# Token-major gates and products for a core's own tokens, and earlier places for two weight loads, in an encoder block on 8 cores

**Trace summary.** How to read it: one execution, slowest core, us unless ns; L and a number is a source line. 1 busy time by engine, 2 the same in 40 slices (tenths; PEclk the granted TensorE clock), 3 DMA queues, 4 the chain that set the end, 5 groups by cost and what they waited for, 6 DMA issues and landing times.

```text
span 565.3 us, 7189 instructions; the slowest of 8 cores (564.2 to 565.3 us)
## 1 busy us (share of the span) xinstructions
PE 556.7 (98%) x3105; PEld 436.2 (77%) x3105; DVE 234.4 (41%) x278; ACT 172.0 (30%) x220; POOL 19.7 (3%) x30
## 2 busy tenths in 40 slices
PE   8999999999999999999999999999999999899997
PEld 7888888888888888888888888876975667766664
DVE  3857444523342642632343437768752232221111
ACT  3745322411222322411032033444673530320021
POOL 0000000000000000000000000010005410000000
PEclk9999999999999999999999999999999999999999
DMA  8968322322422332231154533439979999999993
GB/s 242 321 214 238 135 75 86 139 74 75 142 82 74 108 116 75 80 144 56 57 174 129 180 104 119 150 111 289 333 263 312 309 326 339 348 339 341 343 320 122
DMA packets 16878, 105.79 MB, mean 187 GB/s; under 512 B 2128, under 2 KB 2768, under 8 KB 5328
## 3 DMA queue, kind: packets, MB, share of 16 engines
q1 hardware_dynamic: 16128, 104.41, 55.2%
q10 hardware_dynamic: 720, 0.94, 0.5%
HBM read 105.08 MB, written 0.26 MB: 186 GB/s over the span
## 4 chain that ended last, share of the span: by engine, by line
PE 96%; DVE 1%; DMA 1%; issue 1%; ACT 0%; SPq 0%; DVEq 0%
PE ps_b L1403 18%; PE ps_a L390 7%; PE ps_a L391 7%; PE ps_a L392 7%; PE ps_b L390 6%; PE ps_b L391 6%; PE ps_b L392 6%; PE ps_d L391 4%; PE ps_c L391 4%; PE ps_c L390 4%; PE ps_d L390 4%; PE ps_c L392 4%; PE ps_d L392 4%; PE ps_d L1427 1%; PE ps_a L1526 1%; PE ps_a L1656 1%
## 5 line engine op out<-in xcount | busy, mean ns | idle before, releaser
L542 ACT ACTIVATE w_hi<-raw 128x2048 fp32r<-128x2048 f32 (+1 forms) x33 | 61.1, 1857 | 73.8 <-PE ps_c L392 35.8
L871 DVE TENSOR_TENSOR w_lo<-raw,w_hi 128x2048 fp32r<-128x2048 f32 (+1 forms) x33 | 73.2, 2217 | 1.5 <-ACT w_hi L542 1.3
L390 PE MATMUL ps_a<-x_parts,w_hi 128*128 128x512 f32 x160 | 62.6, 392 | 0.0
L392 PE MATMUL ps_a<-x_parts,w_lo 128*128 128x512 f32 x160 | 62.3, 389 | 0.0
L391 PE MATMUL ps_a<-x_parts,w_hi 128*128 128x512 f32 x160 | 62.3, 389 | 0.0
L390 PE MATMUL ps_b<-x_parts,w_hi 128*128 128x512 f32 x144 | 56.0, 389 | 0.0
L391 PE MATMUL ps_b<-x_parts,w_hi 128*128 128x512 f32 x144 | 56.0, 389 | 0.0
L392 PE MATMUL ps_b<-x_parts,w_lo 128*128 128x512 f32 x144 | 56.0, 389 | 0.0
L1403 PE MATMUL ps_b<-raw,scaled 128*64 128x256 f32 (+1 forms) x448 | 49.9, 375 | 0.0
L1403 PEld LDWEIGHTS ps_b<-raw,scaled 128*64 128x64 f32 x448 | 30.6, 137 | 15.1 <-issue 2.1
L871 DVE TENSOR_TENSOR up_t<-ps_b,row_factor 128x1024 f32<-128x1024 f32 x10 | 12.2, 1223 | 67.2 <-PE ps_b L392 67.2
(11 more groups left out here) (255 smaller groups left out, 836.4 us busy)
## 6 DMA issues: line engine op xcount, KB each, us to landing
raw<-stream SPq DMA_DIRECT2D x89, 1024.0 KB, 10.6
raw<-stream SPq DMA_DIRECT2D x4, 768.0 KB, 5.7
first_raw<-stream SPq DMA_DIRECT2D x3, 768.0 KB, 13.0
h<-xT SPq DMA_DIRECT2D x3, 512.0 KB, 13.3
mem<-memT SPq DMA_DIRECT2D x1, 1024.0 KB, 10.9
raw<-stream SPq DMA_DIRECT2D x2, 512.0 KB, 33.6
h<-xT SPq DMA_DIRECT2D x2, 256.0 KB, 4.6
first_raw<-stream SPq DMA_DIRECT2D x1, 384.0 KB, 7.6
```

What stands on the lines that cost most here:

```text
L390: nc.tensor.matmul(out, a[0], b[0], start=start, stop=False)
L392: return nc.tensor.matmul(out, a[1], b[0], start=False, stop=stop)
L542: return nc.scalar.activation(out, in_, ACT.Copy, scale=scale)
L871: return nc.vector.tensor_tensor(out, a, b, op)
```

**Starting point.**

- time, median of 3 (lowest to highest): 567.64 us (567.36 to 588.53)
- profiled execution, its own time: 567.32 us
- its span, slowest core (all cores): 565.3 us (564.2 to 565.3)
- granted TensorE clock: 0.997 to 1.0 on all cores
- PE, DVE, ACT, POOL busy: 98%, 41%, 30%, 3% of the span
- chain that ended last: PE 96%, DVE 1%, DMA 1%, issue 1%
- bytes read from HBM: 105.08 MB

**Reference program.**

```python
h = x + 0.5 * swiglu(rmsnorm(x, g_ffn1), w1_gate, w1_up, w1_down)          # D_FF = 2816
q, k, v, f, gate_f, gate_a = split(rmsnorm(h, g_mix) @ w_in)
y_f = real(fft2(f over positions and 128 channels, 4 groups)) @ w_fourier_branch
y_a = gqa_axial_attention(q, k, v) @ w_attn_branch      # 16 query heads, 4 key heads, head_dim 64
h = h + (sigmoid(gate_f) * y_f + sigmoid(gate_a) * y_a) @ w_out
h = h + memory_cross_attention(rmsnorm(h), rmsnorm(mem), w_cq, w_ck, w_cv, w_co)   # 256 rows, 4 heads
h = h + 0.5 * swiglu(rmsnorm(h, g_ffn2), w2_gate, w2_up, w2_down)
out = rmsnorm(h, g_final)
```

**Change tried.**

- The gates, the Fourier product and the attention product stay tokens x columns: ACT writes the gate banks straight to `gate_f` and `gate_a`, DVE multiplies the product's bank by the gate (`gated`), adds, and only the merged result is turned (`turn_merged`). The turns of gf, ga and yf are gone.
- In the second feed-forward the columns are ordered so that one unit has up on the lower partitions and gate on the upper, the next the other way round; ACT writes silu(gate) onto the partitions of up in `unit_sb`, DVE multiplies, and one turn (`turn_ff`) serves two units.
- Two chunks of the stream go at F + 8 and F + 16 (KiB) of the dead feed-forward tile as soon as the k chunk is used; `kq`, `p_turned` and `v_rows` move, and the place at 24 is taken out of the ring from k on and comes back later.
- The first piece of q1 is ahead of three waits; the last two k tiles of the memory's second half of values come after the turns of the softmax rows, the first half of values has a bank of its own, and the products with the values run half by half.
- The norm sums of the own tokens (`own_stat`) are made as two matmuls of 64 output partitions in place of one of 128.

```diff
-        if c not in JOINED.values() and not (c >= FIRST["k"] and b in TURNED_PLACES):
+        if c not in JOINED.values() and not (c >= FIRST["k"] and b in (KQ_PLACE, *TURNED_PLACES)):
             free.append((b, c))
-SLOT, BEFORE = places(RING, {FIRST["k"] - 1: 1, FIRST["q0"] + 1: 1, FIRST["q1"] + 1: 1, FIRST["f1"]: 1, FIRST["yf0"]: 3, FIRST["ya0"] + 1: 1, FIRST["ya1"]: 1,
-                             FIRST["ck0"]: 1, FIRST["cv"]: 2, FIRST["ffn2_1"]: 2, FIRST["ffn2_8"] + 1: 1})
+SLOT, BEFORE = places(RING, {FIRST["k"] - 1: 1, FIRST["q0"] + 1: 1, FIRST["q1"] + 1: 1, FIRST["f1"]: 2, FIRST["yf0"]: 4, FIRST["ya1"]: 1,
+                             FIRST["ya1"] + 1: 1, FIRST["out"]: 1, FIRST["cv"]: 2, FIRST["ffn2_1"]: 1, FIRST["ffn2_8"] + 1: 1})
...
-        kq = at("kq", [P, 3, TOKENS], F)
+        kq = at("kq", [P, 3, TOKENS], 24)
...
-        p_turned = at("p_turned", [P, TOKEN_TILES, 2, 2, OWN], F)
+        p_turned = at("p_turned", [P, TOKEN_TILES, 2, 2, OWN], 24)
...
-        raw_kib = [16, 24, 32, F + 32, F + 40, 40, 48, 56, F + 24, hi_kib[2], hi_kib[3], hi_kib[0], X, X + 8,
-                   X + 16, hi_kib[1], 8, F + 32, 0, F + 8, F, F + 16, F + 40]
+        raw_kib = [16, 24, 32, F + 32, F + 40, 40, 48, 56, F + 24, hi_kib[2], hi_kib[3], F + 8, F + 16, X, X + 8,
+                   hi_kib[0], X + 16, hi_kib[1], 8, F + 32, 0, 24, F, F + 40]
...
-            ("chunk_used", HI_LAST[3] + 1), ("chunk_used", FIRST["k"] + 1), ("v_features", 1), ("v_features", 2),
-            ("v_features", 3), V_USED, ("h_turned", D_TILES), ("zt_full", 2), ("scores", N_HEADS // 2),
+            ("chunk_used", HI_LAST[3] + 1), ("chunk_used", FIRST["k"]), ("chunk_used", FIRST["k"]), ("v_features", 1),
+            ("v_features", 2), ("roped", 2), ("v_features", 3), V_USED, ("h_turned", D_TILES), ("zt_full", 2),
             ("scores", N_HEADS // 2), ("pv", N_KV), ("pv", N_KV), ("chunk_used", FIRST["cv"] + 1))))
...
+            def gated(u, n, gate, sigmoids, out):
+
+                dve.wait_ge(S["chunk_used"], LAST_CHUNK[u] + 1)
+                dve.wait_ge(S["sigmoid"], sigmoids)
+                tt(out, unit_bank(u), gate[:, n, :], ALU.mult).then_inc(S["unit_out"], 1)
...
             def own_silu(j):
...
-                nc.scalar.activation(silu_own[j % 2][:, :, :],
-                                     turned_bank(u)[:, 0:2 * OWN].rearrange("p (m t) -> p m t", t=OWN), ACT.Silu)\
-                    .then_inc(S["silu2"], 1)
+                nc.scalar.activation(unit_sb[j // 2 % 2][up_rows, :], unit_bank(u)[gate_rows, :], ACT.Silu,
+                                     scale=own_factor[gate_rows, n:n + 1]).then_inc(S["silu2"], 1)
...
             def own_ff(j):
...
-                tt(ff_own[:, 2 * j:2 * j + 2, :], turned_bank(u)[:, 2 * OWN:].rearrange("p (m t) -> p m t", t=OWN),
-                   silu_own[j % 2][:, :, :], ALU.mult).then_inc(S["ff2"], 1)
+                nc.vector.scalar_tensor_tensor(both[rows, :], unit_bank(u)[rows, :], own_factor[rows, n:n + 1],
+                                               both[rows, :], ALU.mult, ALU.mult).then_inc(S["unit_out"], 1)
...
+            def turn_merged(n):
+                turn(f"ya{n}", unit_sb[n][:, :], S["merged"], n + 1)
+
+            def turn_ff(i):
+
+                turn(f"ffn2_{i}", unit_sb[i % 2][:, :], S["unit_out"], min(U[f"ffn2_{2 * i}"] + 2, U["down2_0"]))
...
+            piece(U["q1"], 0)
             pe.wait_ge(S["n_neg_half"], 2)
             pe.wait_ge(S["token_factor_out"], 1)
             pe.wait_ge(S["own_factor_out"], 2)
-            piece(U["q1"], 0)
...
-            unit(U["gf1"], between=lambda: combine(U["gf0"]))
+            unit(U["gf1"])
...
-            combine(U["gf1"])
...
-            combine(U["ga0"])
...
-            combine(U["ga1"])
...
-            combine(U["yf0"])
...
-                    last = nc.tensor.matmul(bank, both_halves[:, :],
-                                            own_sums[:, 2 * n + half:2 * n + half + 1].to_broadcast([P, 2]),
-                                            start=half == 0, stop=half == 1)
+                    for rows in (LOW, HIGH):
+                        last = nc.tensor.matmul(bank[rows, :], both_halves[:, rows], sums, start=half == 0, stop=half == 1)
...
-            unit(U["ya0"], [("o_out", g + 1, 2 * g) for g in range(N_KV)], between=lambda: combine(U["yf1"]))
-            unit(U["ya1"], between=lambda: combine(U["ya0"]))
+            unit(U["ya0"], [("o_out", g + 1, 2 * g) for g in range(N_KV)])
+            unit(U["ya1"], between=lambda: turn_merged(0))
...
-            memory_values(1, range(D_TILES))
+            memory_values(1, range(D_TILES - LATE))
             for t in range(2):
                 pe.wait_ge(S["c_scaled"], t + 1)
...
             last.then_inc(S["c_turned"], 1)
+            memory_values(1, range(D_TILES - LATE, D_TILES))
             pe.wait_ge(S["c_pt"], 1)
-            pe.wait_ge(S["memory_v"], 2)
-            for i in range(N_CROSS):
-                t, s = i // 2, slice((i % 2) * OWN, (i % 2 + 1) * OWN)
-                for k in range(2):
+            for k in range(2):
+                pe.wait_ge(S["memory_v"], k + 1)
+                for i in range(N_CROSS):
+                    t, s = i // 2, slice((i % 2) * OWN, (i % 2 + 1) * OWN)
...
+                elif j % 2 == 0:
+                    unit(u, between=lambda: turn_ff(j // 2 - 1))
                 else:
-                    unit(u, between=lambda: combine(u - 1))
-            u = U["down2_0"]
-            unit(u, [("ff2", j + 1, 2 * j) for j in range(FF_PAIRS)], between=lambda: combine(u - 1))
+                    unit(u)
+            unit(U["down2_0"], [("taken", TURN[f"ffn2_{i}"] + 1, 4 * i) for i in range(FF_TURNS)],
+                 between=lambda: turn_ff(FF_TURNS - 1))
```

More of the change, by code:

```diff
@@ L125 @@
 UNIT = {tag: u for u, (tag, _, _) in enumerate(UNITS)}
+FF_TURNS = (FF_PAIRS + 1) // 2
+TURNS = ["q0", "q1", "ya0", "ya1", "out0", "out1", "cq", "co0", "co1"] + [f"ffn2_{i}" for i in range(FF_TURNS)]
+TURN = {tag: n for n, tag in enumerate(TURNS)}
 JOINED = {FIRST["ck1"]: FIRST["ck0"], FIRST["co1"]: FIRST["co0"], FIRST["down2_1"]: FIRST["down2_1"] - 1}
@@ L134 @@
 RING = 8
+KQ_PLACE = 1
 TURNED_PLACES = 3, 4
@@ L190, in encoder_block @@
         row_factor = at("row_factor", [P, TOKENS], 96)
-        gate_f = at("gate_f", [P, D_TILES, OWN], 96)
+        gate_f = at("gate_f", [P, 2, COLS], 96)
         square_sum = at("square_sum", [P, TOKENS], 98)
@@ L223, in encoder_block @@
         ff = at("ff", [P, max(PART_TILES), 2, TOKENS], F, F32R)
-        kq = at("kq", [P, 3, TOKENS], F)
-        head_a = at("head_a", [P, 3, TOKENS], F + 6)
+        kq = at("kq", [P, 3, TOKENS], 24)
+        head_a = at("head_a", [P, 3, TOKENS], 64)
         head_b = at("head_b", [P, 3, TOKENS], T)
         head_c = at("head_c", [P, 3, TOKENS], T + 6)
[L228 to L231, removed]
+        partner = at("partner", [P, 2, TOKENS], F)
+        rope_cos = at("rope_cos", [P, TOKENS], F + 4)
+        rope_sin = at("rope_sin", [P, TOKENS], F + 6)
+        v_rows = at("v_rows", [P, TOKEN_TILES, N_KV, HEAD_DIM], F)
         h_turned = at("h_turned", [P, D_TILES, TOKEN_TILES, P], F + 32)
@@ L235, in encoder_block @@
         k_both = at("k_both", [P, 2, 2, TOKENS], 0, F32R)
-        q_hi = at("q_hi", [P, D_TILES, 2, OWN], F + 12, F32R)
+        q_hi = at("q_hi", [P, D_TILES, 2, OWN], F + 4, F32R)
         q_lo = at("q_lo", [P, D_TILES, 2, OWN], T, F32R)
@@ L254, in encoder_block @@
         mem_newton = at("mem_newton", [P, MEM_LEN], T + 11)
-        gate_a = at("gate_a", [P, D_TILES, OWN], X + 24)
+        gate_a = at("gate_a", [P, 2, COLS], X + 24)
         scaled = at("scaled", [P, D_TILES, OWN], X + 28)
@@ L268, in encoder_block @@
         ff_own = at("ff_own", [P, FF_TILES, OWN], T)
-        silu_own = [at(f"silu_own{b}", [P, 2, OWN], T + 11 + .5 * b) for b in range(2)]
         final_t = at("final_t", [P, 2, COLS], X + 26)
@@ L294, in encoder_block @@
         cross_pv_bank = ps_d[LOW, 1, 0:COLS]
+        value_banks = ps_a[:, 1, 0:COLS], ps_b[:, UNIT["co0"] % 2, 0:COLS]
         c_score_bank = ps_c[:, 0, :].rearrange("p (t k) -> p t k", k=MEM_LEN)
@@ L303, in unit_bank, with turned_bank, ff_rows @@
             return ps_b[:, u % 2, 0:unit_cols(u)]
-        def turned_bank(u):
-            return ps_d[:, u % 2 if u >= UNIT["ya0"] else 0, 0:4 * OWN]
+        def turned_bank(tag):
+            return ps_d[:, TURN[tag] % 2 if TURN[tag] >= TURN["ya0"] else 0, 0:4 * OWN]
+        def ff_rows(j):
+            return (LOW, HIGH) if j % 2 == 0 else (HIGH, LOW)
         x_loaded = [sem(f"x_loaded{i}") for i in range(5)]
@@ L336, in encoder_block @@
             "o_out",
-            "sigmoid", "y_gated", "merged",
+            "sigmoid", "merged",
             "mem_squared", "mem_summed", "mem_gained", "mem_stat", "mem_neg_half", "mem_root", "mem_newton",
             "mem_factor", "mem_turned", "mem_column",
```

(156 more changed lines are left out.)

18 lines of the change are left out of this document (5 added, 13 removed).

**Forecast.** The prediction took TensorE, back to back from about 380 us, as the bound while weights keep up; 1.9 + 1.85 + 0.5 + 0.7 - 0.3 = 4.7 us saved gave 563.0 us, range 560.5 to 565.8.

**After the run.** The edit cost 0.69% of the run time.

| | before | changed |
|---|---|---|
| time, median of 7 runs | 567.36 us | 571.71 us |
| ratio to the kernel before, 95% interval | | 1.0069, 1.0057 to 1.0082 |
| profiled execution, its own time | 567.32 us | 571.11 us |
| spans of the 8 cores in it | 564.2 to 565.3 us | 565.0 to 569.0 us |
| PE busy | 556.7 us | 555.4 us |

The changed kernel is 0.7% slower; 563.0 us was forecast.

What follows compares the result with a forecast made beforehand.

Steps and rivals of the forecast that it cites:

- not bind: Stream of weights: two early chunk places let it end 3 to 6 us earlier, so it does not set the end.
- the unused DMA rate: From 406 to 460 us the DMA engines ran at 266 to 329 GB/s, 2.5 MB short of full rate.
- The prediction's sentence on how it might fail: Place at 24 out of the ring: an early chunk lands late, the stream sets the end, time about 568 us.
- The slack of "only some 4 us": At the end: stream lands around 556 us, TensorE ends the last product at 560.3 us, against 4.7 us saved.
- 1.9 + 1.85 + 0.5 + 0.7: TensorE savings in us: gate and Fourier turns 1.9, second feed-forward turns 1.85, token factor wait 0.5, softmax rows wait 0.7.
- The term for the norm sums: End of the chain: the doubled norm-sum matmuls add perhaps 0.3 us.
- The wait for the token factor: TensorE's wait there gets a piece of q1 in front of it, saving 0.5 us.
- that for the turned softmax rows: TensorE's wait there is filled with two k tiles of values, saving about 0.7 of 0.8 us.

**Why the prediction was wrong.**

**Main cause.** The changed load list puts co0 (the weights of the memory attention's output) into a place that is free only after the attention's last values, 450.7 us. Loads are issued in order, so the queue stood for 9.1 us with free places behind co0, and the DMA engines, which had been full, fell to 59 GB/s from 445 to 450 us and 123 GB/s in the 5 us after. The stream came out of it some 2.5 MB behind that of the kernel before (core 0 against core 5: 17.9 against 17.6 MB from 380 to 440 us, 3.2 against 6.0 MB from 440 to 460 us), 7 us at 340 GB/s, and its last weights came at about 562 us in place of 557 us. TensorE, early for the last feed-forward product, the down product, waited for it five times between 540 and 556 us, 5.7 us in all. Shown from both sides. That one release made later in the kernel before, with nothing else changed, took 572.17 us (ratio 1.008, 1.006 to 1.01), as slow as the whole change. co0 moved to another place in the changed kernel took 563.85 us on one chip (ratio to the kernel before 0.994, 0.9922 to 0.9957); on another chip that kernel, with two k tiles of the memory's values in their old order besides, took 563.87 us beside 571.16 us of the changed kernel.

**The step that failed** is "the new places let one or two chunks of 1 MB go there: the stream should end 3 to 6 us earlier and not bind". It counted new places and put against them the unused DMA rate, and it never asked when each place comes free and which load stands at the head of the queue then. In the run the stream ended about 5 us later (562 against 557 us), and it did bind. The prediction's sentence on how it might fail had the right form (a place taken out of the ring, a late load, the stream sets the end) but named an early chunk; the harm was done where that place came back. The slack of "only some 4 us" that the prediction itself found was the warning: a hole of more than that had to show.

**The early loads brought nothing.** From 380 to 440 us the changed kernel moved 289 GB/s, mean of its eight cores, and the one before 299 GB/s: 0.6 MB less, where 1 to 2 MB more were counted on. On the two cores above the first 10 us were better (303 against 224 GB/s), but the place at `hi_kib[0]` now waits for the rotation of q on VectorE, which held the queue 4.7 us, and from 400 to 410 us it was 243 against 340 GB/s. On one chip, the changed computation with the old places and load list had six cores at full clock, which ended at 557.8 to 561.4 us; with the new ones and co0 moved it had six that ended at 557.4 to 561.4 us.

**TensorE's own saving was there, and larger than said.** Up to the start of the down product the terms of the forecast come to 1.9 + 1.85 + 0.5 + 0.7 = 4.95 us. It started 6.2 us earlier on the two profiled cores (534.49 against 540.70 us) and 6.7 us earlier in the mean of eight. A turn in the second feed-forward was taken at 0.37 us, the distance from its start to the next product. Two units took 7.94 us with two turns (522.66 to 530.60 us) and 7.42 us with one (502.64 to 510.06 us), so a turn costs 0.52 us: the products around it pay as well. The Trainium skill, page TensorEngine Tiling (Array Packing), section Key Properties, says that changing the tiling mode drains TensorE; a 128-wide turn between 64-wide products is such a change, and this trace fits that: 0.52 us against 0.37.

**The term for the norm sums had the wrong sign.** Two 64-wide matmuls in place of one 128-wide were booked as 0.3 us more at the end of the chain. There they changed nothing: from the first of them to ScalarE's next step it was 1.12 us before and 1.14 us after, the second half waiting for the sum of squares in both.

```profile
560.31 1.25 PE L1667 MATMUL ps_c<-own_sums,both_halves 128*128 128x2 f32 x8
561.43 0.26 ACT L801 ACTIVATE own_rsq<-ps_c,own_sums 128x1 f32<-128x1 f32 x1 [0.53 <-PE ps_c L1667]
```

```profile
564.03 0.35 PE L1670 MATMUL ps_c<-own_sums,both_halves 128*64 128x2 f32 x8
564.78 0.40 PE L1670 MATMUL ps_c<-own_sums,both_halves 128*64 128x2 f32 x8 [0.40 <-ACT squares_out L788]
565.17 0.26 ACT L800 ACTIVATE own_rsq<-ps_c,own_sums 128x1 f32<-128x1 f32 x1 [0.44 <-PE ps_c L1670]
```

Earlier in the kernel, between 64-wide products, they saved time: four 128-wide ones held TensorE for 0.54 us (498.65 to 499.19 us), the eight 64-wide ones for 0.20 us (495.37 to 495.57 us), 0.6 us in all three places. The wait for the token factor (0.5 us) and that for the turned softmax rows (0.8 us) are gone, as said.

**Sums against what was forecast.** 563.0 us was the forecast, 563.85 us the time with co0 moved. That the two are close is in part luck: there the down product started 7.0 us earlier than in the kernel before, not 4.95 us, and then TensorE waited 2.8 us for weights, so "not bind" was wrong in that kernel too. Its stream ended about 3 us earlier than that of the kernel before (554 against 557 us), but TensorE had gained more.

**What stays open.** On one chip the computation without the stand-still took 570.95 us (new places, co0 moved) and 570.97 us (old places): in the profiled executions six cores ended by 561.4 us, but a pair fell to a granted clock of 0.81 at about 501 us and ended at 568 us; in some others more cores fell. On two other chips the first of them, or kernels within one small edit of it, kept full clock in sixteen executions and took 563 to 565 us. 0.81 is neither full clock nor half. The Trainium skill, page TensorE: Matmul & The Clock Gate, section Seeing it yourself, describes a peak-current limiter that gives 13/16 of the clock (0.81) and takes a whole die once three of its cores run dense matmuls; the level agrees with these rows, the reach and the condition do not, since cores 2 and 3 of the die kept 0.999, and in the kernel before all eight cores had 0.997 and more with TensorE busy for 98% of the span. Whether the changed kernel itself keeps its clock on that chip is not known, and what in the kernel lets the clock fall there was not found.

**What to carry to other kernels.**

When loads are issued in one order, a new place is worth what its release time is worth at the head of the queue: write the list of loads with the time at which each place comes free, before and after, and look for one later than its neighbours. Where TensorE and the stream of weights end within 4 us of each other, taking work off TensorE pays only as far as the stream lets it: here the down product began 6.7 us earlier, and one load held for 9 us turned that into 0.7% more. Repeat a run on a second chip before putting down a lower clock to an edit.

**What the runs showed of the hardware that was not expected.**

- A single late load: in the kernel before, a wait of 9.4 us in place of one of 6.6 us, three loads further up the list, cost 0.8% (572.17 us), although the DMA engines ran at 337 GB/s for the 80 us that followed. The kernel before ran at 342 GB/s there, so there was no spare rate to catch up with.
- A wait for weights can cost more than its own length: behind one of 1.97 us the granted clock fell from full (2.4 GHz) to half (1.2 GHz) for some 3 us, so that 16 products took 2.81 us in place of 1.95 us, and it did so again after 556 us. In the middle of the product that cost little, since the stream set the pace: core 5, at 0.999 of full clock, waited 8.3 us where core 0 waited 5.7 us, and its products ended at 563.5 us, those of core 0 at 564.0 us. Behind the last wait it counts: on core 4 the last 32 products took 5.36 us, on core 5 3.67 us. Windows of core 0 of the changed kernel (columns: length, busy and count of PE, PEld, DVE, ACT and POOL, granted clock, DMA share, GB/s):

```profile
545.00:546.00 1.00, 0.91 (x8) 0.63 (x10) 0.00 (x0) 0.00 (x0) 0.00 (x0) 1.00 1.12 328
546.00:547.00 1.00, 1.00 (x8) 0.62 (x6) 0.00 (x0) 0.00 (x0) 0.00 (x0) 0.51 1.01 352
547.00:548.00 1.00, 0.90 (x6) 0.07 (x2) 0.00 (x0) 0.00 (x0) 0.00 (x0) 0.50 0.91 336
```

- A turn of two 128-wide transposes among 64-wide products costs 0.52 us, not the 0.37 us that the timeline shows between its start and the next.
- On one chip, and not on two others, a pair of cores fell to 0.81 of the clock from one moment (501 us) to the end, while the other six kept it.
